# Down product of the squared-ReLU MLP by Strassen's method, in one core's decoder layer

## The chip, the cores and the metric

The kernel runs on 1 core of one Trainium2 chip. The metric is the device time of one execution in microseconds (us). TensorE (PE in the profile) multiplies matrices, VectorE (DVE), ScalarE (ACT) and GpSimd (POOL) do elementwise work, and SyncE (SP) issues transfers. TensorE runs at one of two clocks, 1.2 or 2.4 GHz; the granted clock is given as a share of the higher.

## The reference, cut

One layer on `x` of 512 tokens by 2048: a mixer (projection, sparse attention, pooling, a recurrent branch, output projection), then an MLP with 8192 hidden units, all in float32. The change is in the MLP:

```python
h = rms_norm(x, g_pre_mlp[l]) * (1.0 + scale2) + shift2
u = jax.nn.relu(h @ w_mlp_up[l])          # 512x2048 @ 2048x8192
y = (u * u) @ w_mlp_down[l]               # 512x8192 @ 8192x2048
x = x + gate2 * rms_norm(y, g_post_mlp[l])
```

`gate2` is the last of six vectors made by `silu(c) @ w_mod + b_mod`.

## The kernel before, in words

Every large matrix product is made in float32 precision from three products of float32r parts: each operand is split into `hi` (ScalarE copies it, rounding) and `lo` (the operand less `hi`, by VectorE or GpSimd), and `three` (L919 to L921) adds hi*hi, hi*lo and lo*hi in PSUM. `w_hi` and `w_lo` are rings of four slots of 128x1024, `raw` is the ring into which weights land.

**Up product (lines 1672 to 1758 on ScalarE, 2274 to 2399 on VectorE).** It is made by Strassen's method, 7 products instead of 8. The hidden units are cut into 32 units of 256; for one unit the weights are four quadrants (`unit_quad`, 4 transfers of 512 KB by SyncE, even units into `raw`, odd ones into `unit_odd`). VectorE makes four sums of quadrants a unit (`weight_sum`, S1, S3, S2, S4, 128x1024 each). For each of the 7 products of a unit ScalarE writes `w_hi` (`op_high`, L1672), VectorE `w_lo` (`op_low`, L2274), and TensorE runs 24 matmuls of 256 columns (`product`). The token side (`b_hi`, `b_lo`, seven forms B11, B21, T1, B22, T3, T2, T4) stays in SBUF. VectorE's `comb` adds the products in seven operations of 128x256, one input in PSUM: one after product 1, five after product 5, one after product 6. Each engine works through an order written out in `after_product`: after product m, that which is due for product m+4, and for m from 2 to 5 one sum of the next unit. ScalarE there also copies product 0 (`first_product`) and, after product 0 of the next unit, does the ReLU and the square of the unit just done (`finish_unit`, 128x1024 in place in one of two buffers `u_st`) and stores it to `u2_s` in HBM.

**Down product (L1682, L1683, L2301, L2304).** The 8192 keys are 64 tiles of 128. In two passes over the output's columns (1024 each), for every key tile: SyncE loads 512 KB of weights and 256 KB of `u2_s`, ScalarE and VectorE split both, and TensorE runs 8 times `three` with 512 columns into all eight PSUM banks. After the first pass VectorE copies the banks to `y2`.

**Gate.** While the first pass runs, GpSimd loads the 32 half rows of `w_mod` (512 KB each, its own DMA queue) and adds them, each times an entry of `c`, into `acc_g` (L898, L900, L902); between the passes TensorE sums over partitions.

**End.** Tile by tile of 128 tokens ScalarE sums squares, VectorE multiplies by the gate (L2494), makes 1/rms, and adds to `x1` (L2512, two halves), and SyncE stores 8 pieces of 512 KB.

GpSimd also makes `w_lo` for the projections (L837) and adds masks (L868); during the up product it has no work.

## Time and profile before

| | us |
|---|---|
| median of 3 runs | 2351.09 |
| lowest, highest | 2349.79, 2357.83 |
| the profiled execution | 2352.11 |
| its span in the trace | 2350.3 |
| mean granted TensorE clock | 0.986 |
| TensorE busy in the span | 2274.2 |

The execution that was profiled took 1.0 us more than the median, and its span is 1.8 us shorter than its time. The up product takes the span from about 968 to 1617, the down product from 1617 to 2341.5. A view by windows says how long each engine was busy in a stretch; a timeline lists the instructions of one engine; a view by line or tile gives the least, the median and the greatest duration of instructions.

### The profile page before, as it was taken

How to read it: one execution, taken by the hardware profiler on the slowest of the kernel's cores; microseconds unless marked ns; L12 is line 12 of the kernel's file. 1: busy time of each engine (PE TensorE's matmuls, PEld its weight loads, DVE VectorE, ACT ScalarE, POOL GpSimd, SP SyncE). 2: the span in 40 equal slices, each digit the busy share in tenths (PEclk: the TensorE clock that was granted, in tenths of full speed). 3: DMA queues.
4: the chain of work that ended last, by engine and by line, in shares of the span. 5: the costliest groups of instructions: out<-in, count | busy, mean ns of one | idle time of the engine just before them, and what ended most of it. 6: DMA issues, size and time to landing. Idle time of an engine off the chain costs nothing.

```text
span 2350.3 us, 33979 instructions
## 1 busy us (share of the span) xinstructions
PE 2274.2 (97%) x13060; PEld 1908.5 (81%) x13060; DVE 1447.9 (62%) x1790; ACT 895.0 (38%) x1187; POOL 554.6 (24%) x344
## 2 busy tenths in 40 slices
PE   5999999999999999989999999999999999999998
PEld 1556687888777788889999999999888888888886
DVE  6749984993247664887777777776544333333335
ACT  4334325222346322754444444444222223222222
POOL 6543334444446000000000000003999200000000
PEclk8999999999999999999999999999999999999999
DMA  8976665333232485333333333335767445444443
GB/s 309 363 290 251 226 231 138 96 93 93 87 119 79 161 318 174 125 117 135 135 134 134 134 134 134 134 134 197 236 214 224 149 153 180 146 135 146 135 123 141
DMA packets 129760, 391.21 MB, mean 166 GB/s; under 512 B 18320, under 2 KB 19984, under 8 KB 117520
## 3 DMA queue, kind: packets, MB, share of 16 engines
q1 hardware_dynamic: 115408, 347.65, 43.0%
q10 hardware_dynamic: 9664, 25.70, 2.8%
q0 software_dynamic: 4608, 16.78, 2.4%
q8 instruction: 52, 0.85, 0.1%
q14 instruction: 28, 0.23, 0.0%
HBM read 356.25 MB, written 33.57 MB: 166 GB/s over the span
## 4 chain that ended last, share of the span: by engine, by line
PE 55%; DVE 2%; issue 0%; ACT 0%; DVEq 0%; ACTq 0%
PE psum L920 19%; PE psum L919 18%; PE psum L921 18%; DVE y L2494 0%; DVE x_in L2512 0%; DVE B_raw L2377 0%; DVE w_lo L2274 0%; DVE T_lo L2361 0%; PE psum L1355 0%; ACT T_hi L1736 0%; DVE B_lo L2361 0%; DVE unit_odd L2293 0%; DVE unit_odd L2296 0%; DVEq L246 0%; ACT w_hi L1682 0%
## 5 line engine op out<-in xcount | busy, mean ns | idle before, releaser
L2301 DVE TENSOR_TENSOR w_lo<-raw,w_hi 128x1024 fp32r<-128x1024 f32 x128 | 176.1, 1375 | 425.1 <-ACT w_hi L1682 425.1
L920 PE MATMUL psum<-w_lo,uin_hi 128*128 128x512 f32 x1024 | 409.5, 400 | 0.0
L919 PE MATMUL psum<-w_hi,uin_hi 128*128 128x512 f32 x1024 | 404.6, 395 | 0.0
L921 PE MATMUL psum<-w_hi,uin_lo 128*128 128x512 f32 x1024 | 402.3, 393 | 0.0
L1682 ACT ACTIVATE w_hi<-raw 128x1024 fp32r<-128x1024 f32 x128 | 135.9, 1061 | 491.5 <-PE psum L921 476.6
L837 POOL TENSOR_TENSOR w_lo<-raw,w_hi 128x1024 fp32r<-128x1024 f32 (+1 forms) x96 | 235.1, 2455 | 355.5 <-ACT w_hi L1386 355.5
L919 PE MATMUL psum<-T_hi,w_hi 128*128 128x256 f32 x1024 | 287.9, 281 | 7.5 <-DVE u_t L2392 5.2
L920 PE MATMUL psum<-T_lo,w_hi 128*128 128x256 f32 x1024 | 287.6, 281 | 0.0
L921 PE MATMUL psum<-T_hi,w_lo 128*128 128x256 f32 x1024 | 287.5, 281 | 0.0
L1386 ACT ACTIVATE w_hi<-raw 128x1024 fp32r<-128x1024 f32 (+1 forms) x128 | 129.4, 1016 | 334.8 <-PE psum L921 293.3
L919 PE MATMUL psum<-h_hi,w_hi 128*128 128x512 f32 (+1 forms) x592 | 239.2, 404 | 14.3 <-issue 9.9
L921 PE MATMUL psum<-h_hi,w_lo 128*128 128x512 f32 (+1 forms) x592 | 236.8, 400 | 0.0
L920 PE MATMUL psum<-h_lo,w_hi 128*128 128x512 f32 (+1 forms) x592 | 236.6, 400 | 0.0
L919 PEld LDWEIGHTS psum<-w_hi,uin_hi 128*128 128x128 f32 x1024 | 192.9, 188 | 50.1
L921 PEld LDWEIGHTS psum<-w_hi,uin_lo 128*128 128x128 f32 x1024 | 192.8, 188 | 46.2
L920 PEld LDWEIGHTS psum<-w_lo,uin_hi 128*128 128x128 f32 x1024 | 192.8, 188 | 44.2
L889 POOL DMA_DIRECT2D gate_slab<-in_w_mod x32 | 19.4, 606 | 854.1 <-PE psum L921 845.2
L919 PE MATMUL psum<-B_hi,w_hi 128*128 128x256 f32 x768 | 215.9, 281 | 4.4 <-DVE w_lo L2274 2.2
L920 PE MATMUL psum<-B_lo,w_hi 128*128 128x256 f32 x768 | 215.6, 281 | 0.0
L921 PE MATMUL psum<-B_hi,w_lo 128*128 128x256 f32 x768 | 215.6, 281 | 0.0
L919 PEld LDWEIGHTS psum<-T_hi,w_hi 128*128 128x128 f32 x1024 | 193.7, 189 | 8.1 <-DVE w_lo L2274 5.4
L920 PEld LDWEIGHTS psum<-T_lo,w_hi 128*128 128x128 f32 x1024 | 193.7, 189 | 0.0
(327 smaller groups left out, 4403.9 us busy)
## 6 DMA issues: line engine op xcount, KB each, us to landing
raw<-in_w_mlp_down SPq DMA_DIRECT2D x128, 512.0 KB, 3.9
raw<-in_w_in SPq DMA_DIRECT2D x88, 512.0 KB, 3.7
mod_ring<-in_w_mod_first SPq DMA_DIRECT2D x32, 1024.0 KB, 8.8
mod_slab<-in_w_mod SPq DMA_DIRECT2D x32, 1024.0 KB, 5.1
raw<-in_w_up_units SPq DMA_DIRECT2D x64, 512.0 KB, 4.3
unit_odd<-in_w_up_units SPq DMA_DIRECT2D x64, 512.0 KB, 5.0
uin<-u_s SPq DMA_DIRECT2D x128, 256.0 KB, 4.2
raw<-in_w_out SPq DMA_DIRECT2D x32, 512.0 KB, 5.9
```

The source lines that it names most:

```text
L837: nc.gpsimd.tensor_tensor(w_lo[:, s % RING, :, 0:n], raw[:, s % RING, :, 0:n], w_hi[:, s % RING, :, 0:n].bitcast(F32), ALU.subtract).then_ ...
L889: pool.dma_start(gate_slabs[q % 2][:], w_mod_d[:, k, first:first + D // 2]).then_inc(gate_landed[q % 2], 16)
L919: nc.tensor.matmul(o, a_hi, b_hi, start=first, stop=False)
L920: nc.tensor.matmul(o, a_hi, b_lo, start=False, stop=False)
L921: return nc.tensor.matmul(o, a_lo, b_hi, start=False, stop=last)
L1386: nc.scalar.activation(hi, r, ACT.Copy).then_inc(hi_ready, 1)
L1682: nc.scalar.activation(w_hi[:, slot, :, :], raw[:, slot, :, :], ACT.Copy).then_inc(down_hi, 1)
L2301: V.tensor_tensor(w_lo[:, slot, :, :], raw[:, slot, :, :], w_hi[:, slot, :, :].bitcast(F32), ALU.subtract).then_inc(down_lo, 1)
```

## The change

1. **Down product.** 4 blocks of keys (`kb`), in each 4 blocks of columns of 512 (`c`), in each 2 halves of the keys (`j`): 32 sub-blocks `n`, each with 4 weight quadrants, four weight sums on VectorE, and 7 products of 24 matmuls of 256 columns, now with the tokens as the stationary operand. The weights stand in HBM by quadrants (`w_down_units`).
2. **Forms.** The seven forms of the squared `u` are made while the up product runs. After the square of a unit, GpSimd does four subtractions of 128x256 (T3, T1, T2, T4) in `uf`, ScalarE copies all seven forms to `f_hi` (128x1792), GpSimd subtracts for `f_lo` (128x1792), and ScalarE issues two stores to `u2f` in HBM. `u_st` and `s_tmp` have one buffer each after the first units.
3. **Loads.** For every block of keys SyncE loads 14 pieces of 1 MB of forms (7 forms, two halves) beside 8 times 4 quadrants of 512 KB.
4. **Accumulators.** A product of the two halves of keys stays in its PSUM bank; after the second half VectorE adds up the seven (`evict`, inputs 128x512 in PSUM) and from the second block of keys on adds four shared parts from SBUF to `y` (`add_part`, 128x512).
5. **Gate.** Its 32 half rows are loaded by SyncE beside slabs 72 to 87 of the projections and added by VectorE (32 operations of 128x1024) near the end of the projections; the sum over partitions is in the last projection group. GpSimd issues no transfers any more.
6. **End.** Squares of the first three blocks of columns and their product with the gate (GpSimd) come during the last block of keys; after the last product VectorE finishes two tiles of tokens at a time.

The core of the diff (names shortened to what the text below uses):

```diff
+            def forms(unit, first=False):
+                pool.wait_ge(u_sq_ready, unit + 1)
+                ch.put(nc.gpsimd.tensor_tensor(uf[:, U_T3, :], uf[:, U_B22, :], uf[:, U_B12, :], ALU.subtract))
+                loop_link(nc.gpsimd.tensor_tensor(uf[:, U_T1, :], uf[:, U_B12, :], uf[:, U_B11, :], ALU.subtract), unit, 1)
+                loop_link(nc.gpsimd.tensor_tensor(uf[:, U_T2, :], uf[:, U_B22, :], uf[:, U_T1, :], ALU.subtract), unit, 2)
+                nc.gpsimd.tensor_tensor(uf[:, U_T4, :], uf[:, U_B21, :], uf[:, U_T2, :], ALU.subtract).then_inc(f_formed, 1)
+                pool.wait_ge(f_formed, unit + 1)
+                pool.wait_ge(f_hi_ready, unit + 1)
+                if not first:
+                    pool.wait_ge(f_stored, unit * 32)
+                nc.gpsimd.tensor_tensor(f_lo[:], uf[:, U_B11:, :], f_hi[:].bitcast(F32), ALU.subtract).then_inc(f_lo_ready, 1)
...
             def finish_unit(n, i):
+                if not at_start(i) or n:
+                    act.wait_ge(f_lo_ready, unit)
+                nc.scalar.activation(uf[:, 0:QUADS, :], u, ACT.Square).then_inc(u_sq_ready, 1)
+            def forms_high(n, i):
+                act.wait_ge(f_formed, unit + 1)
+                if not at_start(i) or n:
+                    act.wait_ge(f_stored, unit * 32)
+                nc.scalar.activation(f_hi[:], uf[:, U_B11:, :], ACT.Copy).then_inc(f_hi_ready, 1)
+            def store_forms(n, i):
+                act.wait_ge(f_lo_ready, unit + 1)
+                act.wait_ge(f_hi_ready, unit + 1)
+                for hl, part in enumerate((f_hi[:].bitcast(F32), f_lo[:])):
+                    act.dma_start(u2f[:, hl, :, bass.ds(unit, 1), :], part.rearrange("p (f u) b -> p f u b", u=1)).then_inc(f_stored, 16)
...
             def after_product(n, m, i, last=False):          # ScalarE
                 if m == 0:
+                    if at_start(i) and n == 3:
+                        store_forms(1, 0)
                     finish_unit(n - 1, i)
+                if m == 3:
+                    forms_high(n - 1, i)
+                if m == 6:
+                    store_forms(n - 1, i)
...
             def comb(n, m, i):                                # VectorE
                 if m == 1:
                     dve.wait_ge(p1_ready, i * BLOCK + n + 1)
+                    elif not at_start(i) or n:
+                        dve.wait_ge(u_sq_ready, i * BLOCK + n)
...
+            def load_form(m, j, kb):
+                sp.wait_ge(op_used, kb * (DN_SUB * OPS) + (N_OPS - (2 - j) * OPS + m + 1))
...
+            def load_first_form(m, j):
+                sp.wait_ge(op_used, N_OPS - OPS + m + 1)
...
+            def after_down(n, m, kb, last=False):             # VectorE
+                c, j = divmod(n, 2)
+                if j == 1 and m:
+                    evict(c, n, m, kb, last)
+                if OPS * n + m + RING < DN_SUB * OPS:
+                    dn_low(*divmod(OPS * n + m + RING, OPS), kb)
+                elif not last:
+                    dn_low(0, OPS * n + m + RING - DN_SUB * OPS, kb + 1)
+                if m == 0:
+                    dn_sum(n, 3, kb)
+                elif m <= 3 and n + 1 < DN_SUB:
+                    dn_sum(n + 1, m - 1, kb)
+                elif m <= 3 and not last:
+                    dn_sum(0, m - 1, kb + 1)
...
+                for k in range(DN_PAIRS // 2):                # TensorE, one product
+                    a, w = divmod(TOK * k, 512)
+                    pair = DN_PAIRS // 2 * j + k
+                    for t in range(2):
+                        tok = slice(P * t, P * t + P)
+                        o = dn_bank(m)[:, TOK * t:TOK * t + TOK]
+                        last = three(o, b_hi[name][:, pair, tok], b_lo[name][:, pair, tok], w_hi[:, slot, a, w:w + TOK],
+                                     w_lo[:, slot, a, w:w + TOK], (j, k, t) == (0, 0, 0), (j, k, t) == (1, DN_PAIRS // 2 - 1, 1))
+                last.then_inc(op_used, 1)
...
+            for h in range(2):                                # VectorE, the end
+                dve.wait_ge(y2_squared, TT * c + 2 * h + 2)
+                for t in (2 * h, 2 * h + 1):
+                    ch.put(V.tensor_tensor(y_row(t, c), y_row(t, c), g2_of(c), ALU.mult))
+                for t in (2 * h, 2 * h + 1):
+                    for half in (slice(0, D // 2), slice(D // 2, D)):
+                        V.scalar_tensor_tensor(x1, y_of[h][:, t % 2, half], stat[:, 2, t:t + 1], x1, ALU.mult,
```

## Rows read from the trace of the kernel before

**Rows 1.** The page's first part: engine, busy us (share of span), instructions.

```profile
PE 2274.2 (97%) x13060; PEld 1908.5 (81%) x13060; DVE 1447.9 (62%) x1790; ACT 895.0 (38%) x1187; POOL 554.6 (24%) x344
```

**Rows 2.** Windows: stretch, length, busy us by engine, granted clock, DMA share, GB/s.

```profile
120.00:160.00 40.00, 36.97 (x276) 22.34 (x271) 18.62 (x43) 15.02 (x23) 19.91 (x12) 1.00 0.97 375
985.00:1020.00 35.00, 26.52 (x210) 25.82 (x209) 33.39 (x34) 21.49 (x28) 0.00 (x0) 0.95 0.22 69
1020.00:1617.00 597.00, 597.00 (x5078) 597.00 (x5078) 470.34 (x550) 292.17 (x306) 0.00 (x0) 1.00 0.36 134
1617.00:2341.50 724.50, 724.20 (x3108) 582.84 (x3107) 288.96 (x304) 210.28 (x285) 198.99 (x94) 1.00 0.52 169
```

**Rows 3.** One line, L919: ns least/median/greatest, first and last start us.

```profile
L919 PE MATMUL psum<-T_hi,w_hi x1024: 277/280/552, 985.7 to 1616.9; 128*128 128x256 f32 x171
L919 PE MATMUL psum<-w_hi,uin_hi x1024: 394/394/774, 1617.3 to 2340.7; 128*128 128x512 f32 x171
```

**Rows 4.** Timeline of VectorE over one up unit: start us, us, instruction, idle before.

```profile
1301.64 1.22 DVE L2274 TENSOR_TENSOR w_lo<-s_tmp,w_hi 128x1024 fp32r<-128x1024 f32 x1
1302.77 1.22 DVE L2296 TENSOR_TENSOR raw<-raw 128x1024 f32<-128x1024 f32 x1
1303.90 0.42 DVE L2399 TENSOR_TENSOR u_st<-psum,u_t 128x256 f32<-128x256 f32 x1
1305.19 2.45 DVE L2274 TENSOR_TENSOR w_lo<-raw,w_hi 128x1024 fp32r<-128x1024 f32 x2 [0.87 <-ACT w_hi L1672]
1307.93 0.42 DVE L2387 TENSOR_TENSOR u_st<-psum,p_t 128x256 f32<-128x256 f32 x1 [0.29 <-PE psum L921]
...
1321.02 0.41 DVE L2397 TENSOR_TENSOR u_st<-psum,strassen 128x256 f32<-128x256 f32 x1
1321.35 1.21 DVE L2274 TENSOR_TENSOR w_lo<-s_tmp,w_hi 128x1024 fp32r<-128x1024 f32 x1
```

**Rows 5.** Timeline of ScalarE in the same unit.

```profile
1304.10 1.06 ACT L1672 ACTIVATE w_hi<-raw 128x1024 fp32r<-128x1024 f32 x1 [3.75 <-DVE raw L2296]
1305.07 0.36 ACT L1758 ACTIVATE p_t<-psum 128x256 f32<-128x256 f32 x1
...
1307.36 1.06 ACT L1745 ACTIVATE u_st<-u_st 128x1024 f32<-128x1024 f32 x1
1308.60 0.34 ACTq L1751 DMA_DIRECT2D u_s<-u_st  x1
1309.13 1.06 ACT L1672 ACTIVATE w_hi<-raw 128x1024 fp32r<-128x1024 f32 x1 [0.71 <-ACT u_st L1745]
```

**Rows 6.** One tile, uin: a ScalarE copy of half that width.

```profile
L1683 ACT ACTIVATE uin_hi<-uin x128: 608/615/620, 1610.1 to 2320.2; 128x512 fp32r<-128x512 f32 x128
```

**Rows 7.** Timeline of VectorE near the end of the projections.

```profile
603.01 1.23 DVE L2150 TENSOR_TENSOR pool_sq<-pool_sq 128x1024 f32<-128x1024 f32 x1 [52.56 <-ACT lru_sq L1552]
604.15 3.43 DVE L2150 TENSOR_TENSOR lru_sq<-lru_sq 128x1024 f32<-128x1024 f32 x1
607.61 2.79 DVE L2150 TENSOR_TENSOR pool_sq<-pool_sq 128x512 f32<-128x512 f32 x1
```

**Rows 8.** Timeline of GpSimd in the same stretch, three subtractions in one row.

```profile
604.00 8.66 POOL L837 TENSOR_TENSOR w_lo<-raw,w_hi 128x1024 fp32r<-128x1024 f32 x3 [12.80 <-ACT w_hi L1386]
```

**Rows 9.** One line, L2198: VectorE with one input in PSUM, GpSimd at work.

```profile
L2198 DVE CUSTOM_DVE_ANT_0 probs<-psum,bm x28: 673/681/693, 694.0 to 756.8; 128x512 f32<-128x512 f32 x28
```

**Rows 10.** Lines L837 and L855: GpSimd's subtractions of three sizes.

```profile
L837 POOL TENSOR_TENSOR w_lo<-raw,w_hi x96: 523/2403/4463, 40.2 to 669.5; 128x1024 fp32r<-128x1024 f32 x88, 128x160 fp32r<-128x160 f32 x8
L855 POOL TENSOR_TENSOR k_lo<-k_t,k_hi x6: 1323/1346/1368, 700.1 to 746.4; 128x512 fp32r<-128x512 f32 x6
```

**Rows 11.** Timeline of VectorE at the end; then landing of the output's stores.

```profile
2342.05 0.68 DVE L2494 TENSOR_TENSOR y<-psum,g_bc 128x512 f32<-128x512 f32 x1
...
2344.70 2.48 DVE L2512 SCALAR_TENSOR_TENSOR x_in<-y,stat,x_in 128x1024 f32<-128x1024 f32 x2
...
DMA to landing us min/median/max: 2.6/2.7/2.8
```

More of the change, by code:

```diff
@@ L763, in _ @@
[L763 to L777 removed]
+            load_down(0, 0)
@@ new lines, in loop_link @@
+            def loop_link(instruction, unit, nth):
+                instruction.then_inc(t_chain, 1)
+                pool.wait_ge(t_chain, unit * 2 + nth)
+            forms(0, True)
+            with pool.Fori(1, UNITS) as unit:
+                forms(unit)
+            pool.wait_ge(g_landed, 48)
+            for c in range(DN_KEYS - 1):
+                pool.wait_ge(y2_squared, TT * c + TT)
+                for t in range(TT):
+                    y = y_row(t, c)
+                    nc.gpsimd.tensor_tensor(y, y, g2_of(c), ALU.mult).then_inc(y_gated, 1)
@@ L1127, in norm_sums @@
                     last.then_inc(norm_summed, 1)
+                if j == SG - 2:
+                    pe.wait_ge(gate_step, GATE_HALVES)
+                    for k in range(KD):
+                        last = nc.tensor.matmul(bank(STAGE["g10"], 2)[:, k:k + 1], acc_g[:, P * k:P * k + P], ones[:, 0:1], start=True, stop=True)
+                    last.then_inc(gate_sum, 1)
             group(G_V + 1, STAGE["g11"], tokens_out, h, after=norm_sums)
             pe.wait_ge(root_ready, 2)
+            pe.wait_ge(gate_read, 1)
             def scores_of(it):
@@ L1339, in _ @@
-            for j in range(DN_GROUP):
-                down_ready(0, j)
-                for nth, t in enumerate(((2, 0, 3, 1), (0, 2, 1, 3))[TURN_HALF]):
-                    if j == 0:
-                        pe.wait_ge(comb_ready, N_COMBS * UNITS - (6, 4, 1, 0)[nth])
-                    for half in range(2):
-                        last = down(j, t, half, j == 0, False)
-                last.then_inc(down_used, 1)
-            with pe.Fori(1, UK // DN_GROUP - 1) as i:
-                down_group(i)
@@ L1374, in _ @@
+            for n in range(DN_SUB):
+                for m in range(OPS):
+                    down(n, m, 0)
+            with pe.Fori(1, DN_KEYS) as kb:
+                for n in range(DN_SUB):
+                    for m in range(OPS):
+                        down(n, m, kb)
         @block.scalar
@@ L1829, in _ @@
[L1829 to L1843 removed]
+            y2_count = [0]
@@ L2152, in _ @@
             dve.sem_inc(branch_dve, 1)
+            for q in range(GATE_FIRST, GATE_HALVES):
+                gate_add(q)
             def head_split(hd):
```

623 lines of the change are left out of this document (357 added, 266 removed).

## The prediction, made before the changed kernel was run

> **What bounds the kernel now.** I read the page's busy shares first: TensorE is busy 2274.2 of 2350.3 us, the others far less [rows 1]. Then the windows: in the up product from 1020 to 1617 TensorE is busy all the time at the full clock, and so it is from 1617 to 2341.5, the down product (724.2 of 724.5 us) [rows 2]. VectorE is busy 79% of the first stretch (470.34 of 597 us) and 40% of the second, GpSimd idle in the first. So TensorE sets both stages, and VectorE stands close behind it in the up product, where one fifth of its time is free. What has to be asked of the change is what it takes from TensorE in the down product, and what it lays on VectorE's last fifth in the up product.
>
> **Down product, TensorE.** The 3072 matmuls of 512 columns take the 724.5 us from 1617 to 2341.5 [rows 2, 3]. The new one has 32 sub-blocks x 7 products x 24 = 5376 matmuls of 256 columns, just as many and of the same form as the up product. One up unit (168 matmuls) takes 19.71 us, from one w_lo of S1 at 1301.64 to the next at 1321.35 [rows 4]. 32 x 19.71 = 630.7 us: 93.8 us less. Stationary and moving side change roles, but both are loads of 128x128 and 256 columns as in the up product, so I take its pace.
>
> **Down product, VectorE and ScalarE.** Two sub-blocks (39.4 us) hold 14 w_lo and 8 sums of 128x1024, at 1.13 us from start to start [rows 4]: 24.9 us. To these come 7 additions with an input in PSUM and 4 from SBUF, 128x512, about 0.68 us each [rows 9, 11]: 7.5 us, and some 1 us of waits for one another. That is 33 of 39.4 us. They all fall in the second sub-block, which then has 21 us of work in 19.7; the lag of 1.5 to 3 us is inside the lead of four ring slots (three products of 2.8 us, less 2.4 us for a copy and a subtraction). No cost; without that lead it would be 16 x 1.5 = 24 us. ScalarE has 7 x 0.97 us a sub-block and doesn't count.
>
> **Up product: GpSimd's forms against VectorE.** This is the term that decides. The row where both are at work: VectorE's 128x1024 operation took 1.23 us alone, and 3.43 when GpSimd was subtracting, and one of 128x512 2.79 us [rows 7]; GpSimd's three took 8.66 us, 2.40 each and 1.4 us between for VectorE's turn [rows 8, 10]. They took strict turns: 3.43 is a whole 2.40 less the start, then 1.14. With one input in PSUM nothing of the kind shows: 28 operations within 673 and 693 ns while GpSimd added masks [rows 9]. So of a unit's VectorE work the 11 operations from SBUF (7 w_lo, 4 sums) take turns with GpSimd, and the 7 of `comb` do not. The Trainium skill says the same under SBUF — State Buffer, "Who interferes with whom", and adds that the second to come "fully blocks"; by a shared-bandwidth reading instead, the loss would be about half and the sum below would come out near the middle rival.
>
> What GpSimd does a unit: between 128x160 (523 ns at least) and 128x1024 (2403) the slope is 2.18 ns an element [rows 10]; so 0.73 us for 256 elements, four times, and 4.07 us for 1792 (in proportion to 128x1024 it would be 4.2).
>
> Now one unit worked through, from the end of VectorE's last sum S4 (time 0; 1303.99 in the trace), with the orders of the code. ScalarE: w_hi of product 3 needs that sum, ends at 1.1; the two stores of forms, which now stand here, 0.35 us each with a gap, 1.9; product 0's copy 2.2; w_hi of 4 3.2; ReLU 4.2; square 5.3; w_hi of 5 6.3 (durations and spacing from [rows 5]; the store that goes took 0.7 us behind the square). VectorE: w_lo 3 from 1.2 to 2.4, w_lo 4 from 3.3 to 4.45, the addition after product 1, which now waits for the square because `u_st` has one buffer, from 5.4 to 5.8. GpSimd: T3 5.4 to 6.1, T1 to 6.9; VectorE's w_lo 5 wants to start at 6.35, gets 6.9 to 8.05; T2 8.05 to 8.8; w_lo 6 8.8 to 9.95; T4 to 10.7; VectorE S1 and w_lo 0 of the next unit to 13.0. ScalarE copies the forms from 10.8 to 12.55 (0.17 us and 0.87 ns an element by [rows 5, 6]). f_lo takes the next turn, 13.0 to 17.1. Then VectorE: S3, w_lo 1, S2 to 20.5, the five of `comb` at 0.33 us [rows 4] to 22.2, w_lo 2 and S4 to 24.4. That is the cycle: 12.5 us of operations from SBUF, 2.4 of `comb`, 6.1 blocked by GpSimd, 3.4 waiting for ScalarE's chain. These waits are there before too (0.87 us ahead of w_lo 3 [rows 4]), and they can't be used, since S4, w_hi, copy, ReLU and square follow each other. 24.4 against 19.71 is 4.7 us a unit. TensorE then stands still about 3 us ahead of product 1 and 1 us ahead of product 2; it is no longer the bound. Forms of units 0 to 30 fall in the up product, and the first two units are made together without them in the way, so 30 units: 141 us, less 4 us that the lead of w_lo absorbs once: +137 us. Ends for the cycle: 23 us (small operations that cost 0.5 us and meet nothing) and 25.5 us (f_lo 4.5 us, the chain 0.5 us later), so +95 to +170.
>
> Where TensorE stood still for 8.5 of 35 us, from 985 to 1020, the granted clock was 0.95, that is partly 1.2 GHz [rows 2]; gaps of 3 us once a unit may bring stretches at 1.2 GHz. TensorE has 4.7 us to spare a unit by then, so I cost it at nothing; with a loss of 1 us a unit it is +30, inside the range.
>
> **Transfers.** A piece of forms is 1.05 MB, at 375 GB/s, the most the windows show [rows 2], 2.8 us. Within a block of keys: 14.7 MB of forms and 16.8 of weights in 158 us, 200 GB/s, is no bound. Bunched at the change to a new block the queue of SyncE holds 14 pieces and three units of weights; for blocks 1 to 3 the first seven are issued one sub-block earlier and all is there some us before it is wanted. For block 0 all 14 wait for the last up unit: 14 x 2.8 + the second unit's weights 5.6 + half of the third's 2.8 + two units' stores 9.8 = 57 us after product 0 of that unit, and VectorE wants that third unit about 47 us after it, with 6.5 us of lead: some 5 us of standstill, between 0 and 15. By the table of peaks in the Trainium skill's SBUF — State Buffer (HBM 358 GB/s) it would be 3 us more. The stores, 1 KB pieces, have 9 us before the next forms need their buffer: nothing.
>
> **Gate.** VectorE is idle for 52.56 us up to 603 [rows 7], and 18 of the 32 additions of 1.2 to 2.4 us fall there, 14 behind; SyncE's queue waits with them (`gate_step`), with the projections' slabs 4 behind it, loaded over 20 us ahead. Nothing, up to 5 us. GpSimd's old additions, which beside the down product were hidden, go for nothing.
>
> **End.** Before, from TensorE's last matmul (2341.5) to the end of the span 8.8 us. After: last product, two additions and their waits 1.6 us; then for each of two pairs of tiles 0.3 + 1.3 (two gate products [rows 11]) + 1.2 (1/rms) + 4 x 1.2 (L2512 [rows 11]) = 7.6 us; then 3.1 us for the last store: 19.9 us. The first pair's work can't start early, since it stands behind the last `evict` in VectorE's order. +11 us (8 to 13).
>
> **Sum.** -93.8 + 137 + 5 + 11 = +59. On the profiled run's 2352.1 that is 2411, and the median stands 1.0 below it: 2410 us.
>
> **Rivals.**
> - *Partly hidden* (faster): GpSimd's small operations fall into VectorE's waits and the chain overlaps with f_lo's block, so that only the loads add: 12.5 + 2.4 + 6.1 = 21.0 us a unit, +1.3 x 30 = +39 us, in all 2351 - 94 + 16 + 39 = 2312 us. For it: VectorE has a fifth idle. Against: the order, as worked above.
> - *Fully hidden* (faster): f_lo meets waits and `comb` alone and the cycle stays at 19.71: 2351 - 94 + 16 = 2273 us. It needs 6.1 us in a slack of 4.1; the sum speaks against it, unless a GpSimd operation holds the path for a shorter time than its record.
> - *More than the forms* (slower): above the cycle, VectorE's eviction isn't carried by the ring (+24), transfers at each block's change (+4 x 8), or the clock (+30): 2445 us and more. For it: 21 us of work in every second sub-block. Against: the average of 33 in 39.4.
> - *The saving isn't there*: matmuls of 256 columns with tokens stationary go slower than the up product's. With the forms' cost, 2500 us. Nothing in the trace speaks for it.
>
> **Chances.** Forecast 0.61 (own range 2370 to 2445), partly hidden 0.19, fully hidden 0.10, more 0.09, no saving 0.01. The range takes in the forecast and the partly hidden case from 2300 on: 2300 to 2445, and leaves out the rest. A measurement of this kernel can tell 0.3%, 7 us, from no change. Faster by more than that: fully hidden and most of partly hidden, 0.25; within it: between partly hidden and the forecast, 0.05; slower: 0.70.
>
> **What would show it.** In the up stage: the distance from one w_lo<-s_tmp to the next (24.4 against 19.7 us), VectorE operations of 5 us beside f_lo, 7 of `comb` unchanged, TensorE waiting for w_lo and no longer busy all the time. In the down stage 19.7 us a sub-block with TensorE at 100%, but for a few us in the first. After the last matmul 20 us. If the up stage still takes 19.7 us a unit, the turns between VectorE and GpSimd are what I misread; if TensorE waits in the down stage, the ring's lead or the transfers.

## The result, and the profile after

The changed kernel takes 2451.74 us, the median of four runs (2448.63 to 2454.66), against 2351.41 (2349.79 to 2357.83) for the one before in the same series: a ratio of 1.0421, 95% interval 1.0397 to 1.0445. It is 100 us slower; the prediction was 2410 with 2445 as its upper end, so the direction and the main cause, GpSimd's hold on VectorE in the up product, were right, and the size was not: in the down product and at the gate the sum had terms at nothing, or next to it, that were not. The profiled spans are 2350.3 and 2451.0 us, the mean granted clocks 0.986 and 0.973.

The page's first part, after (for before see [rows 1]): TensorE is busy for less time, by 29.5 us, in a span that is 100.7 longer.

```profile
PE 2244.7 (92%) x15364; PEld 1997.8 (82%) x15364; DVE 1910.8 (78%) x2044; ACT 976.4 (40%) x1201; POOL 661.4 (27%) x422
```

Windows of after (stretch, length, busy us by engine, granted clock, DMA share, GB/s): the last two projection groups up to the attention, the stretch of the up product of [rows 2], the down product.

```profile
599.40:710.10 110.70, 99.43 (x421) 78.92 (x422) 53.73 (x40) 30.96 (x35) 40.31 (x20) 0.92 0.51 168
1020.00:1617.00 597.00, 524.75 (x4231) 510.01 (x4229) 526.86 (x465) 277.57 (x281) 221.01 (x125) 0.99 0.47 164
1751.80:2429.70 677.90, 655.23 (x5376) 654.40 (x5376) 531.83 (x513) 254.62 (x270) 34.71 (x17) 0.98 0.50 190
```

The first of them in the kernel before, where TensorE never stops:

```profile
596.10:687.80 91.70, 91.70 (x391) 72.98 (x390) 26.17 (x20) 30.96 (x35) 40.19 (x19) 1.00 0.28 86
```

In the up stretch TensorE is idle 72 of 597 us, where it had no gap [rows 2]. Where each stage begins, by the first matmul with that stage's operands, gives the ledger of the spans:

| stretch | before | after | difference | forecast |
|---|---|---|---|---|
| start to the last two projection groups | 596.1 | 599.4 | +3.3 | 0 |
| these two groups, up to the attention | 91.7 | 110.7 | +19.0 | 0 (up to 5) |
| attention to the up product | 279.8 | 279.8 | 0 | 0 |
| up product, with its start | 649.7 | 762.0 | +112.2 | +137 |
| down product | 724.2 | 677.9 | -46.3 | -93.8 + 5 |
| after the last matmul | 8.8 | 21.3 | +12.5 | +11 |

They add up to the 100.7, but for rounding; where the last matmul ends is known to some 0.3 us. The first line says nothing: in the kernels below this stretch ended between 592.5 and 604.0, at 596.2 in one with the gate's additions and at 597.3 in the one without. Inside the down product the 32 sub-blocks of 168 matmuls, from first matmul to first matmul, take 20.16 us each, but for three pairs: 0 and 1 (21.75, 38.60), 15 and 16 (24.65, 22.36), 23 and 24 (24.64, 21.73). So the 677.9 us are 32 x 19.71 = 630.7, and 14.4 for the 0.45 us more of each sub-block, 20.0 for the first pair, 12.7 for the other two.

VectorE over one up unit of after (start us, us, instruction, idle before and what ended it; lines are left out at the dots). Beside [rows 4] one sees the sum S3 (L2417) take 5.10 us instead of 1.2, and four short waits:

```profile
1299.00 1.76 DVE L2399 TENSOR_TENSOR w_lo<-raw,w_hi 128x1024 fp32r<-128x1024 f32 x1
1300.69 1.75 DVE L2415 TENSOR_TENSOR s_tmp<-unit_odd 128x1024 f32<-128x1024 f32 x1
1302.37 1.21 DVE L2399 TENSOR_TENSOR w_lo<-unit_odd,w_hi 128x1024 fp32r<-128x1024 f32 x1
1303.50 5.10 DVE L2417 TENSOR_TENSOR unit_odd<-unit_odd 128x1024 f32<-128x1024 f32 x1
...
1314.85 0.42 DVE L2611 TENSOR_TENSOR u_st<-psum,u_t 128x256 f32<-128x256 f32 x1
1316.14 1.23 DVE L2399 TENSOR_TENSOR w_lo<-unit_odd,w_hi 128x1024 fp32r<-128x1024 f32 x1 [0.87 <-ACT w_hi L1728]
1317.80 1.23 DVE L2399 TENSOR_TENSOR w_lo<-unit_odd,w_hi 128x1024 fp32r<-128x1024 f32 x1 [0.44 <-ACT w_hi L1728]
1319.91 0.42 DVE L2599 TENSOR_TENSOR u_st<-psum,p_t 128x256 f32<-128x256 f32 x1 [0.89 <-ACT uf L1792]
1320.79 3.29 DVE L2399 TENSOR_TENSOR w_lo<-unit_odd,w_hi 128x1024 fp32r<-128x1024 f32 x2 [0.46 <-ACT w_hi L1728]
1324.01 1.75 DVE L2415 TENSOR_TENSOR s_tmp<-raw 128x1024 f32<-128x1024 f32 x1
```

GpSimd in the same unit: `f_lo` (L981) starts 0.1 us ahead of S3 and holds it for its own 4.12 us; the four small differences stand beside the last two `w_lo` and S1.

```profile
1303.40 4.12 POOL L981 TENSOR_TENSOR f_lo<-uf,f_hi 128x1792 f32<-128x1792 f32 x1 [2.04 <-ACT f_hi L1800]
1319.89 0.74 POOL L973 TENSOR_TENSOR uf<-uf 128x256 f32<-128x256 f32 x1 [12.37 <-ACT uf L1792]
1320.58 0.74 POOL L974 TENSOR_TENSOR uf<-uf 128x256 f32<-128x256 f32 x1
1321.40 1.60 POOL L975 TENSOR_TENSOR uf<-uf 128x256 f32<-128x256 f32 x1
1323.08 1.60 POOL L976 TENSOR_TENSOR uf<-uf 128x256 f32<-128x256 f32 x1
```

From S1 (1300.69) to S1 (1324.01) is 23.32 us. TensorE's waits on the page, part 5 (matmuls and their count, busy us and ns of one, then the idle time before them and what ended most of it): they are for the up product's `w_lo`.

```profile
L1010 PE MATMUL psum<-T_parts,w_hi 128*128 128x256 f32 x1024 | 291.8, 285 | 34.0 <-DVE w_lo L2399 26.4
...
L1010 PE MATMUL psum<-B_parts,w_hi 128*128 128x256 f32 x768 | 223.8, 291 | 57.2 <-DVE w_lo L2399 54.9
```

### The profile page after: what moved, and what is told of

It is laid out like the page before. It is cut to its first block, busy times and chain, and to the rows that moved or that the text cites. A ratio compares the mean times of both kernels' runs of the same rounds, so it can differ in the third digit from the quotient of the medians.

```text
span 2451.0 us, 39441 instructions
## 1 busy us (share of the span) xinstructions
PE 2244.7 (92%) x15364; PEld 1997.8 (82%) x15364; DVE 1910.8 (78%) x2044; ACT 976.4 (40%) x1201; POOL 661.4 (27%) x422
## 4 chain that ended last, share of the span: by engine, by line
PE 25%; DVE 13%; issue 13%; ACT 4%; DMA 2%; ACTq 2%; DVEq 0%; POOL 0%; POOLq 0%
PE psum L1010 8%; PE psum L1011 8%; PE psum L1012 8%; DVE w_lo L2399 3%; ACT w_hi L1728 2%; DVE s_tmp L2415 2%; DMA u2f<-f_lo 2%; ACTq L1808 1%; ACT u_st L1788 1%; DVE unit_odd L2423 1%; DVE unit_odd L2417 1%; DVE unit_odd L2420 1%; DVE w_lo L2430 1%; DVE raw L2420 1%; DVE raw L2423 1%
## 5 line engine op out<-in xcount | busy, mean ns | idle before, releaser
L1010 PE MATMUL psum<-T_parts,w_hi 128*128 128x256 f32 x1024 | 291.8, 285 | 34.0 <-DVE w_lo L2399 26.4
L1010 PE MATMUL psum<-w_hi,T_parts 128*128 128x256 f32 x1024 | 289.3, 283 | 3.1 <-DVE w_lo L2430 3.1
L1012 PE MATMUL psum<-w_hi,T_parts 128*128 128x256 f32 x1024 | 289.6, 283 | 0.0
L1011 PE MATMUL psum<-w_lo,T_parts 128*128 128x256 f32 x1024 | 289.6, 283 | 0.0
L1011 PE MATMUL psum<-T_parts,w_hi 128*128 128x256 f32 x1024 | 288.2, 281 | 0.0
L1012 PE MATMUL psum<-T_parts,w_lo 128*128 128x256 f32 x1024 | 288.1, 281 | 0.0
L1010 PE MATMUL psum<-B_parts,w_hi 128*128 128x256 f32 x768 | 223.8, 291 | 57.2 <-DVE w_lo L2399 54.9
L1010 PE MATMUL psum<-w_hi,B_parts 128*128 128x256 f32 x768 | 220.3, 287 | 22.4 <-DVE w_lo L2430 13.7
L1010 PEld LDWEIGHTS psum<-T_parts,w_hi 128*128 128x128 f32 x1024 | 194.0, 189 | 40.7 <-DVE w_lo L2399 31.9
L1012 PE MATMUL psum<-w_hi,B_parts 128*128 128x256 f32 x768 | 220.1, 287 | 0.0
L1011 PE MATMUL psum<-w_lo,B_parts 128*128 128x256 f32 x768 | 220.0, 286 | 0.0
L1011 PE MATMUL psum<-B_parts,w_hi 128*128 128x256 f32 x768 | 217.6, 283 | 0.0
L1012 PE MATMUL psum<-B_parts,w_lo 128*128 128x256 f32 x768 | 217.4, 283 | 0.0
L1010 PEld LDWEIGHTS psum<-w_hi,T_parts 128*128 128x128 f32 x1024 | 194.2, 190 | 3.3 <-DVE w_lo L2430 3.3
L1011 PEld LDWEIGHTS psum<-T_parts,w_hi 128*128 128x128 f32 x1024 | 194.2, 190 | 0.0
## 6 DMA issues: line engine op xcount, KB each, us to landing
T_parts<-u2f SPq DMA_DIRECT2D x32, 1024.0 KB, 13.9
```

The source lines that it names most:

```text
L1010: nc.tensor.matmul(o, a_hi, b_hi, start=first, stop=False)
L1011: nc.tensor.matmul(o, a_hi, b_lo, start=False, stop=False)
L1012: return nc.tensor.matmul(o, a_lo, b_hi, start=False, stop=last)
```

## The experiments

Twelve kernels ran. Where a total is of one run, the argument goes by the stages of its trace, since the kernel before, run again beside these kernels, took from 2352 to 2367 us. Ratios are to those runs, with a median of 2358.97 or 2359.17 us, and not to the 2351.41 above.

**1. Is it the turns between GpSimd and VectorE?** The theory of the prediction against one in which ScalarE's chain sets the unit's length.

```diff
-                nc.gpsimd.tensor_tensor(f_lo[:], uf[:, U_B11:, :], f_hi[:].bitcast(F32), ALU.subtract).then_inc(f_lo_ready, 1)
+                nc.gpsimd.memset(f_lo[:], 0.0).then_inc(f_lo_ready, 1)
-            with pool.Fori(1, UNITS) as unit:
+            for unit in range(1, UNITS):
```

> Changed kernel, but GpSimd's subtraction that makes f_lo in the up product is a memset of the same 128x1792 (so f_lo is zero: the low parts of the forms are left out of the down product); its four small subtractions stay. It reads nothing from SBUF, and keeps every wait. Theory A (VectorE's operations with two SBUF inputs and GpSimd's reads take strict turns): the changed kernel's unit of 23.3 us loses f_lo's 4.1 us and falls to 19.7 to 20.2 us, TensorE's own pace; VectorE's 5.1 us operation is 1.2 us again; 95 to 110 us less than the changed kernel, about 2345 us. Theory B (the unit is long because ScalarE, VectorE and GpSimd hand the forms from one to the next, whatever GpSimd's operation reads): the unit stays above 22 us, since only the 2 us that a memset is shorter go, and only if they are on the chain.

GpSimd's loop over units is written out as well; GpSimd isn't the bound in the changed kernel (in the unit above it waits 12.37 us for ScalarE's square), so I take the effect for that of `f_lo`.

The total was 2341.75 us. The up product fell from 762.0 to 656.2 us, the median unit from 23.32 to 19.91. VectorE and GpSimd while the fill ran: S3 starts 0.44 us ahead of it, runs beside it and takes 1.21 us, and the `w_lo` that starts 1.19 us after the fill, and before its end, takes 1.23.

```profile
1316.33 1.21 DVE L2417 TENSOR_TENSOR raw<-raw 128x1024 f32<-128x1024 f32 x1
1317.96 1.23 DVE L2399 TENSOR_TENSOR w_lo<-raw,w_hi 128x1024 fp32r<-128x1024 f32 x1 [0.42 <-ACT w_hi L1728]
...
1316.77 1.60 POOL L981 MEMSET f_lo<- 128x1792 f32 x1 [2.58 <-issue]
```

In the changed kernel GpSimd was first by 0.1 us, so the order of starts could have been the difference. It isn't: in seven earlier units of this trace, those with the fill from 1080 to 1197 us, the fill starts 0.15 to 0.29 us ahead of S3, and S3 takes 1.21 us all the same.

ScalarE's chain, its copies and its stores are all still there, and so are VectorE's short waits for them (0.87, 0.43, 0.89 and 0.46 us). So `f_lo`'s hold on VectorE was what made the unit longer. A fill is also 2.5 us shorter than the subtraction, but the unit fell by 3.4. With the hold gone the chain's waits cost nothing: TensorE is busy 590.76 of the 597 us from 1020. The small differences, still read from SBUF, still cost turns (0.75, 0.75, 1.60, 1.60 us), also for nothing.

**2. The same sums on VectorE.** If turns are the cause, the way out is to pay the sums themselves. The two stores of a unit are also issued apart here, the first after product 4 in ScalarE's order and the second after product 1 of the next unit, so that they no longer stand between S4 and the square; this kernel changes both things at once.

```diff
-                nc.gpsimd.tensor_tensor(f_lo[:], ...)                       # and the four of 128x256
+            def form_sums(unit):                                            # VectorE, after product 1 of the next unit
+                V.tensor_tensor(uf[:, U_T1, :], uf[:, U_B12, :], uf[:, U_B11, :], ALU.subtract).then_inc(t_chain, 1)
+                ...
+            def form_low(unit, piece, first=False):                         # 4 forms after product 6, 3 after product 0
+                V.tensor_tensor(f_lo[:, part, :], uf[:, U_B11 + part.start:U_B11 + part.stop, :],
+                                f_hi[:, part, :].bitcast(F32), ALU.subtract).then_inc(f_lo_ready, 1)
```

> Changed kernel, all work on the forms by VectorE (four subtractions of 128x256 behind the addition of product 1; f_lo in two pieces, where VectorE waits for ScalarE's w_hi), GpSimd idle in the up product, f_hi and f_lo stored apart and ScalarE's stores out of the chain from S4 to the square. Theory A (turns with GpSimd set the 23.3 us): VectorE's work is 12.5 + 2.4 + 3.5 = 18.4 us a unit, part of it in waits of 3.4 us, and the unit falls to 19.7 to 20.5 us: up product 650 to 675 us instead of 762. Theory B (what sets it is the amount of work for the forms wherever it is done): above 21.5 us. In all about 2345 us by A, which the kernel before would still beat or equal.

2340.18 us (2332.72 to 2348.07), a ratio of 0.9904 (0.9869 to 0.9939) to the kernel before: some 1% faster. The up product takes 657.7 us. The two parts of `f_lo` now fill the places where VectorE waited for `w_hi`:

```profile
1314.77 1.21 DVE L2656 TENSOR_TENSOR f_lo<-uf,f_hi 128x1024 f32<-128x1024 f32 x1
1315.90 1.22 DVE L2416 TENSOR_TENSOR w_lo<-unit_odd,w_hi 128x1024 fp32r<-128x1024 f32 x1
1317.04 0.95 DVE L2656 TENSOR_TENSOR f_lo<-uf,f_hi 128x768 f32<-128x768 f32 x1
1317.91 1.22 DVE L2416 TENSOR_TENSOR w_lo<-unit_odd,w_hi 128x1024 fp32r<-128x1024 f32 x1
```

Of the window from 1020 to 1617 VectorE is now busy 561.73 us and TensorE 589.87. The 2.16 us of `f_lo` on VectorE are dearer to that engine than nothing, and far cheaper than 4.12 us of GpSimd that stop it. This also answers what the waits are worth: here the operations put into them were free, while in the changed kernel GpSimd's `f_lo` held VectorE outside them.

**3. The gate.** First without it (the vector `gate2` keeps only its bias):

```diff
-                if GATE_AT <= s < GATE_AT + GATE_HALVES // 2:
-                    load_gate(2 * (s - GATE_AT))
-                    load_gate(2 * (s - GATE_AT) + 1)
...
-                    V.scalar_tensor_tensor(acc, gate_slabs[q % 2][:], c_act[:, k:k + 1], acc, ALU.mult, ALU.add).then_inc(gate_step, 1)
+                    dve.sem_inc(gate_step, 1)
```

> Changed kernel without the gate's 32 loads and 32 additions near the end of the projections (the accumulator is zero, so the gate vector is only its bias: that part of the result is left out). Theory A (VectorE's additions, paced by loads at 7.2 us a pair, run until 658.7 us and hold up v_lo and with it the last projection group): the 11.7 us gap of TensorE and the low clock beside it go, the attention starts at 688 again instead of 710 us, 22 us less, about 2430 us. Theory B (the projection stage is slower for another reason, such as the moved tensors or weight slabs that land later): most of the 22 us stay.

The total was 2434.60 us, and the stretch of 110.7 us took 98.4; the first theory had the whole 22 us in the additions, and that was too much. 12.3 of the 19.0 are loads and additions. The other 6.7 are the sum over partitions, moved here from the middle of the down product: its 32 matmuls take 4.0 us in this trace (683.4 to 687.4), and the clock is at the lower level for 6.8 us from 686.5. Where the 12.3 come from shows VectorE's timeline of the changed kernel: `v_lo`, for which TensorE waits, stands behind the last addition, and these come at the pace of SyncE's loads, each waiting for its own.

```profile
647.41 4.25 DVE L2261 SCALAR_TENSOR_TENSOR acc_g<-gate_slab,c_act,acc_g 128x1024 f32<-128x1024 f32 x2 [1.56 <-DMA gate_slab<-in_w_mod]
654.45 1.56 DVE L2261 SCALAR_TENSOR_TENSOR acc_g<-gate_slab,c_act,acc_g 128x1024 f32<-128x1024 f32 x1 [2.78 <-DMA gate_slab<-in_w_mod]
657.49 1.29 DVE L2261 SCALAR_TENSOR_TENSOR acc_g<-gate_slab,c_act,acc_g 128x1024 f32<-128x1024 f32 x1 [1.49 <-DMA gate_slab<-in_w_mod]
658.69 2.48 DVE L2150 TENSOR_TENSOR v_lo<-psum,v_hi 128x512 fp32r<-128x512 f32 x4
```

The loads wait in turn for the additions: there are two buffers, and the load at 643.31 was issued as the addition that freed its buffer ended, at 643.28; a load lands after 4.4 us in the median. Before, that `v_lo` started at 642.24. TensorE then stands still for 11.3 us (its next matmul, the first that needs the banks which `v_lo` frees, is at 661.33), and in the 17 us from 655 its clock is 0.65. The view of waits gives this gap no cause ("issue"), so it is the two kernels of this section that show it. The second kernel moves the loads to slabs 72 to 83, 88, 89, 92 and 93 and the last 8 additions behind `v_lo`:

```diff
-            for q in range(GATE_FIRST, GATE_HALVES):
+            for q in range(GATE_FIRST, 24):
                 gate_add(q)
...
             head_split(1)
+            for q in range(26, GATE_HALVES):
+                gate_add(q)
             dve.wait_ge(gate_sum, 1)
```

> Changed kernel with the last eight of the gate's half rows loaded beside slabs 88, 89, 92 and 93, and added behind v_lo instead of ahead of it. Theory A (the 11.7 us standstill of TensorE is v_lo waiting behind the additions): it goes, with the low clock beside it; from the first matmul of the last-but-one projection group to the attention 98 to 101 us instead of 110.7, the rest being the sum over partitions that was moved there. Theory B (loads and additions hold the weight slabs back in SyncE's queue): the standstill comes back at a later slab and the stretch stays above 106 us.

101.2 us instead of 110.7 (in all 2433.92), and the gap is gone: 600 to 660 of this kernel, TensorE busy throughout.

```profile
600.00:660.00 60.00, 60.00 (x256) 47.64 (x255) 38.67 (x27) 16.34 (x20) 27.75 (x11) 1.00 0.51 175
```

**4. The two pairs of slow sub-blocks at 15/16 and 23/24.** They are where the third and the fourth block of keys begin: 14 pieces of forms arrive (408 GB/s in the 10 us from 2091), and TensorE's loop over `kb` jumps back. At the second block (7 and 8), where the loop is entered, nothing is slow. The changed kernel's wait has no engine and no transfer as its end:

```profile
PE psum L1010 <- issue: 8.6, 2, 4.3
```

(waited for: us in total, times, longest). The loop was written out on TensorE alone:

```diff
-            with pe.Fori(1, DN_KEYS) as kb:
+            for kb in range(1, DN_KEYS):
```

> Changed kernel with TensorE's loop over blocks of keys 1 to 3 written out, so that its program has no jump there. Theory A (the two standstills of 4.6 us ahead of blocks 2 and 3, which wait for nothing in the profile, are the jump back to a loop of 2688 instructions): both are gone, and 9 to 14 us with the clock that fell behind them. Theory B (they are instructions that land late because seven form loads of 1 MB are under way): they stay, perhaps ahead of block 1 too.

The total was 2440.84 us. Both pairs fell to 20.16 us a sub-block, the down product to 666.6 us, in spite of a first pair that was 1.2 us longer. From 1850 to 2400 TensorE is now never idle, first line this kernel, second the changed one:

```profile
1850.00:2400.00 550.00, 550.00 (x4585) 550.00 (x4585) 447.23 (x436) 214.18 (x229) 14.40 (x8) 1.00 0.50 187
```

```profile
1850.00:2400.00 550.00, 541.35 (x4480) 540.95 (x4479) 436.59 (x432) 209.60 (x220) 1.06 (x1) 0.99 0.49 183
```

The transfers are the same in both (from 2087 to 2107 and from 2250 to 2270 this kernel moves 408 and 409 GB/s, with TensorE busy all the time), so it was the jump. A jump back alone is not enough, though. In the up product TensorE also runs in a loop, of four units (672 matmuls where this one has 1344), and the kernel before jumps back there six times without a gap (597.00 of 597 us busy [rows 2]). The loads of instructions tell the two apart (queue q8 of the trace, pieces of 16 KB). In the changed kernel there is none from 1174 to 1756 us, while the loop of the up product runs. In the down product one comes about every 15 us, and around the standstill from 2094.6 to 2098.9 four come close together, at 2090.4, 2095.9, 2101.8 and 2108.2. Written out, they keep their even distance there too (2078.2, 2093.7, 2108.4). So TensorE stood still, it seems, until instructions at the loop's start had been loaded again. No run changes the length of the loop alone, and none has this jump without the burst of forms beside it.

**5. The pace of 20.16 us.** Two kernels. In the first the two token tiles are the outer loop, so that twelve matmuls in a row, not three, go to the same half of a bank:

```diff
-                for k in range(DN_PAIRS // 2):
-                    ...
-                    for t in range(2):
+                for t in range(2):
+                    for k in range(DN_PAIRS // 2):
```

> Changed kernel, but each product of the down stage runs its two blocks of 128 tokens one after the other (4 key tiles each) instead of in turns, so that TensorE changes the half of the PSUM bank once a product instead of 7 times. Theory A (the pace of 0.120 us a matmul against the up product's 0.117 comes from changing the PSUM half): a sub-block falls from 20.16 to about 19.75 us, 13 us less in 32. Theory B (it comes from the roles: tokens stationary, weights moving): it stays 20.16 us.

Sub-blocks stayed at 20.16 us, the down product at 678.5, the total was 2458.74. In the second the roles of the operands are exchanged:

```diff
-                        tok = slice(P * t, P * t + P)
+                        col = slice(w + P * t, w + P * t + P)
...
-                        last = three(o, b_hi[name][:, pair, tok], b_lo[name][:, pair, tok], w_hi[:, slot, a, w:w + TOK],
-                                     w_lo[:, slot, a, w:w + TOK], ...)
+                        last = three(o, w_hi[:, slot, a, col], w_lo[:, slot, a, col], b_hi[name][:, pair, :],
+                                     b_lo[name][:, pair, :], ...)
```

> The changed kernel with the two roles of each matmul of the down product exchanged: a 128x128 piece of the weights is now held by TensorE and the 256 tokens of the form stream past it, as the up product does it; the number, size and order of the matmuls, the waits and the transfers stay. (What comes out of the down product is a transposed arrangement, so its result isn't the product.) Theory A, the slower pace of the down product (20.16 us for a sub-block of 168 matmuls, 0.1200 us each, against 0.1173 in the up product) comes from which operand is held: undisturbed sub-blocks fall to about 19.7 us, and the down product from 678 to about 664. Theory B, it comes from something beside the matmuls that both versions share (the transfers, VectorE's additions, the waits at each product's start): undisturbed sub-blocks stay at 20.16 us and the total within 5 us of 2452.

2437.11 us, the down product 670.5: sub-blocks of 19.93 in the first three blocks of keys, 19.71 in the last. Matmuls recorded in 180 and in 80 us, this kernel and then the changed one:

```profile
1900.00:2080.00 180.00, 180.00 (x1519) 180.00 (x1518) 145.43 (x144) 68.32 (x68) 0.00 (x0) 1.00 0.58 222
2300.00:2380.00 80.00, 80.00 (x684) 80.00 (x683) 67.07 (x68) 36.39 (x48) 0.00 (x0) 1.00 0.32 115
```

```profile
1900.00:2080.00 180.00, 180.00 (x1502) 180.00 (x1501) 141.87 (x138) 67.90 (x67) 0.00 (x0) 1.00 0.56 212
2300.00:2380.00 80.00, 80.00 (x669) 80.00 (x668) 65.61 (x66) 35.36 (x46) 0.00 (x0) 1.00 0.29 106
```

TensorE is busy all the time in all four; only the matmuls come closer together, 117 instead of 120 ns in the last block. So half of the 0.45 us, and in the last block all of it, goes with which operand is held. With the tokens held the pace was 120.0 ns in every undisturbed sub-block of all the kernels here.

The other half is not of the roles. With the weights held there are two paces, 117.3 and 118.7 ns (19.71 and 19.93 or 19.94 us for 168 matmuls), and the same work takes either. The two versions of experiment 7 that load all bytes differ only in the order of the loads for the down product; the up unit takes 19.71 us in the trace of the first and 19.94 in that of the second. It is 19.71 before [rows 4] and 19.94 in experiments 1 and 2, and in this kernel it changes at the second jump back. The load on the transfers doesn't sort them: from 1800 to 1890 this kernel moves 125 GB/s at the slower pace, the kernel before 133 from 1200 to 1600 at the faster. What chooses between the two stays open, and so does why a held tile of tokens costs 1.3 to 2.7 ns a matmul more.

**6. The first pair of sub-blocks, 60.4 us instead of 40.3.** TensorE waits there, in the changed kernel, for `w_lo` (line of the waits from 1745 to 1840: us in total, times, longest):

```profile
PE psum L1010 <- DVE w_lo L2430: 16.8, 3, 10.9
```

Behind that stands ScalarE, first ahead of `f_hi` and then ahead of the first `part`, both times for the stores of forms (its timeline):

```profile
1780.50 1.70 ACT L1800 ACTIVATE f_hi<-uf 128x1792 fp32r<-128x1792 f32 x1 [14.24 <-DMA u2f<-f_lo]
...
1799.11 0.60 ACT L1871 ACTIVATE part<-psum 128x512 f32<-128x512 f32 x1 [10.55 <-DMA u2f<-f_lo]
```

Is it the order of the queue? SyncE waits for each unit's stores before it loads a piece that contains it:

```diff
-            for m in range(2, OPS):
+            for m in range(2, 5):
+                load_first_form(m, 0)
+            sp.wait_ge(f_stored, 2 * 16 * (UNITS - 1))
+            for m in range(5, OPS):
                 load_first_form(m, 0)
-            for m in range(OPS):
+            for m in range(2):
+                load_first_form(m, 1)
+            sp.wait_ge(f_stored, 2 * 16 * UNITS)
+            for m in range(2, OPS):
                 load_first_form(m, 1)
```

> Changed kernel, with SyncE holding back the form loads of the first block of keys: three of the fourteen behind the wait for unit 30's two stores, and five of them behind the wait for unit 31's. Theory A (ScalarE stands 14.2 and 10.5 us for stores that are queued behind 14 MB of form loads, and TensorE 11.2 and 3.4 us with it): these waits shrink to a few us, and of the 20 us that sub-blocks 0 and 1 take too long (21.75 and 38.6 for 20.16 each) at least 12 go. Theory B (the first block's 14 MB are late by themselves, as the transfer part of the prediction has it): the standstill only moves to the held-back forms, sub-blocks 0 to 2 together stay within 5 us of 80.5 us.

No gain: 61.6 us for the pair, 2454.33 in all. ScalarE's waits for stores fell to 2.2 and 4.3 us, and TensorE now waited for the forms themselves (its waits in this kernel, 1745 to 1840):

```profile
PE psum L1015 <- DVE w_lo L2435: 7.2, 3, 3.9
PE psum L1015 <- issue: 5.7, 1, 5.7
PE psum L1015 <- DMA T_parts<-u2f: 4.9, 1, 4.9
```

Is it the number of bytes? Half of them left out:

```diff
-                sp.dma_start(b_all[dn_tile(m)][:, :, half * j:half * j + half, :].bitcast(F32),
-                             u2f[:, :, FORMS.index(DN_FORM[m]), half * j:half * j + half, :]).then_inc(form_landed[m][j], 16)
+                sp.dma_start(b_all[dn_tile(m)][:, 0:1, half * j:half * j + half, :].bitcast(F32),
+                             u2f[:, 0:1, FORMS.index(DN_FORM[m]), half * j:half * j + half, :]).then_inc(form_landed[m][j], 16)
```

> The changed kernel with half the bytes in the 14 form loads of the down product's first block: only the rounded parts are loaded, 7 instead of 14 MB; the low parts keep what the tiles held before, so the product of this block lacks its true low parts. The waits, the order of the transfers and the matmuls stay. Theory A, the standstill at the change of stage (sub-blocks 0 and 1 together 60.4 us against 40.3 undisturbed) is the time of the bytes: sub-blocks 0 and 1 fall to 45 to 50 us together, and the total to about 2440. Theory B, it is the chain of the last two units (their forms, the stores, then the loads that wait for them), whatever is behind it: they stay at 56 to 61 us, the total at 2448 to 2455.

53.2 us (2440.06 in all), between the two theories: 7 MB are worth 7.2 of the 20 us. `f_hi` still waited 12.8 us for the store of the unit before it.

**7. The three mends in one.** Sums by VectorE (2), gate late (3), no loop on TensorE in the down product (4).

> The three edits together: forms by VectorE, last gate additions behind v_lo, TensorE's loop over blocks of keys written out. If the causes add up: up product 650 to 675 us (762), projections 10 us less, down stage 667 us (678), so 2451 - 100 - 10 - 11 = about 2325 us, 1% faster than the kernel before. If they are one cause seen at three places, the sum is worth clearly less than its parts, above 2345 us.

2318.12 us (2316.51 to 2322.9), a ratio of 0.9826 (0.9793 to 0.9859): 1.7% faster than the kernel before. Up product 650.4 us (some 6 of the 7.3 less than in experiment 2 are the faster of the two paces, 28 units at 0.23), down 663.5, the gate's stretch 99.9, after the last matmul 20.4. In it the order of experiment 6 was tried again, since the last stores come earlier with the sums on VectorE:

> The version with three mends (sums by VectorE, no loop on TensorE in the down product, last gate additions behind the rope stage's), and in it the loads of the first block's forms reordered: the three that need only unit 28's stores first, then those that hold units 29 and 30. Theory A, with the sums by VectorE the last stores come early enough that the order now pays: sub-blocks 0 and 1 fall from 58.5 us together to 50 to 54, total 2310 to 2315, ratio to the kernel before 0.980. Theory B, the bytes set it: 57 to 61 us together, total within 4 us of 2318.

2320.8 us (2313.14 to 2327.75), ratio 0.9829 (0.9788 to 0.987); the first three sub-blocks took 26.9, 31.1 and 20.9, together 0.3 us more than without. The order isn't it. Then the half bytes again, in this version:

> The version with three mends (2318 us) and in it only the rounded parts of the first block's forms loaded (7 instead of 14 MB; the product of this block lacks its true low parts). In the trace of the three-mended version ScalarE's copy of the first sum stands 17.8 us behind the last unit's stores, which travel behind the form loads. Theory A, bytes ahead of the last stores are all of it: sub-blocks 0 and 1 fall from 58.5 us together to 45 or less, total about 2305. Theory B, half of the loads removed gives back a part only, as in the changed kernel (7 us of 20), since the chain from the last unit through its two stores to the copy remains: 49 to 54 us, total 2309 to 2313.

Here the pair took 44.7 us instead of 58.5, as the first theory had it: 13.9 of the 18.2 us. The total of the one run was 2297.68 us. ScalarE's wait for the last stores, with all bytes and then with half:

```profile
ACT part L1886 <- DMA u2f<-f_lo: 17.8, 1, 17.8
```

```profile
ACT part L1886 <- DMA u2f<-f_lo: 4.6, 1, 4.6
```

So the last stores land later the more bytes of loads are on the way beside them. Where the sums are on VectorE, half of the bytes are three quarters of the standstill; with the forms on GpSimd they are a third, and the rest I could not separate (the chain from one unit's store to the next unit's `f_hi` is my reading; no run takes it away alone).

## Why the prediction was right or wrong

**Turns (right).** The order of the unit came out as worked: S3 held for the length of `f_lo`, `w_lo` and S1 held by the small ones, `comb` with its inputs from PSUM unchanged at 0.41 us, waits for ScalarE ahead of product 1. `f_lo` took 4.12 us against 4.07 estimated. Experiment 1 shows that this makes the unit longer: with `f_lo`'s reads gone and all else of the chain in place, TensorE set the pace again.

**Size of the up term (over by 25 us).** 23.3 us a unit against 24.4. Two sizes in it were too large. The time for which GpSimd holds VectorE is 5.4 us a unit, read from the timeline (3.9 at S3, 1.0 and 0.5 at `w_lo` and S1), not 6.1: two of the small ones fell beside a `comb` and a wait. And the waits for ScalarE are 2.7 us (0.87, 0.44, 0.89, 0.46), not 3.4. That is 1.4 us less; VectorE's own operations took 0.3 more, so the cycle is 1.1 shorter. The bound of 23 us had this case.

**Partly and fully hidden (rightly not chosen).** The 21.0 us of the first needed the waits to overlap with `f_lo`. They are filled in experiment 2, not here, since `f_lo` waits for `f_hi`, which comes later in ScalarE's order.

**More than the forms (its number came true, its causes did not).** The measured time is above this rival's 2445 us, but it had the excess in the eviction, which cost nothing, in the transfers at each block's change, where only block 0 stood still for them, and in the clock of the up product, which stayed at the higher level from 1195.8 to 1752.2 us.

**The saving of the down product (wrong, by the most).** The step "I take its pace" failed: 20.16 us with the tokens held instead of 19.71, +14.4 us; the rival that named it had a chance of 0.01 and a price of 90 us, and no small form of it stood in the range. Half of this is the roles; the other half is that 19.71 was the faster of two paces (experiment 5), which one row could not show. The back jump of TensorE's loop was not thought of: +12.7. At the change to block 0 the forecast was 5 us of standstill, 0 to 15; it is 20.0. The sum of bytes there was taken as a queue that ends in time for VectorE's first use, and the step left out that ScalarE, in its order, stands behind the last two units' stores, that these land later beside the loads, and that TensorE's clock goes down with such a gap (it was at the lower level for 13.7 us around the one that ended at 1787.5).

**Evictions (right).** Sub-blocks with and without them take the same 20.16 us.

**Gate (wrong).** "Nothing, up to 5 us" cost 19.0. VectorE's idle 52.56 us [rows 7] were there and were used, but with two buffers the additions wait for loads and the loads for additions, about 6.9 us a pair (14 pairs from 553.3 to 650.5), where VectorE's own work is 2.6 a pair. So the last of them ended at 658.8, and what they then delayed was `v_lo`, not the weight slabs that the prediction looked at. The sum over partitions was not costed at all where it moved to. What it cost before is in the old down product (3072 matmuls at the undisturbed pace of 233.3 ns are 716.7 us, of 724.2), and the forecast counted that as saved within the 724.5.

**End (right).** +12.5 against +11.

**Clock (wrong in kind, small).** It was costed at nothing in the up product, and it did cost nothing there: the clock stayed at the higher level in spite of TensorE's gaps (busy for 490.5 of the 556.4 us from 1195.8). It was not costed at the gate and at the two kinds of gap in the down product, where the slow restart is part of the price: each gap of 4.3 us cost 6.4.

In sum: up -25, pace +14, jumps +13, first pair +15, gate +19, end +1.5, early noise +3: +41 beyond the forecast of +59. That the miss is no larger is luck: the up term was 25 us too large, and without this error the forecast would have been 66 us short.

## What to carry to other kernels

Before work is moved to an idle GpSimd, lay its operations beside VectorE's in time: where both read two inputs from SBUF, nearly the whole of GpSimd's duration was added to VectorE's here (3.9 of 4.1 us), and the same sums on VectorE itself took half of that. A term that is costed at nothing because an engine is idle needs the pace of whatever feeds it, and the name of what stands behind it in that engine's order. When a forecast rests on a pace read from one trace of another stage, a per cent or two belongs in the range, for the operands' roles and for a pace that differs from trace to trace: over 5376 matmuls 2.3% was 14 us.

## What the runs showed of the hardware

- GpSimd's subtraction of 128x1792 held VectorE's sum for 3.9 of 4.1 us (S3 5.10 us instead of 1.21); GpSimd's fill of the same tile, which reads nothing, took 1.60 us beside a VectorE sum of 1.21, whichever started first. The Trainium skill says it so in SBUF — State Buffer, "Who interferes with whom": a VectorE instruction with two SBUF inputs contends with a GpSimd instruction that reads SBUF, not with one that only writes it. The trace agrees with both halves.
- The jump back of TensorE's loop over 1344 matmuls: 4.3 to 4.5 us without any matmul in every kernel that kept it, 6.1 to 6.7 us with the restart in the changed kernel; nothing when written out. The jumps back of a loop of 672 matmuls: no gap, and no load of instructions while it ran (none in 582 us, against one of 16 KB every 15 us in the longer loop).
- Matmuls of 256 columns against a held tile of tokens came every 120.0 ns; against a held tile of weights every 117.3 or every 118.7 ns, and the same up product had the one in one trace and the other in the next, all at the full clock.
- Stores of 0.9 MB landed after 6.3 us in the median, and one after 26.6 us, with seven loads of 1 MB issued in the 7 us ahead of it and five more while it was on its way.
- Loads of forms and weights moved 408 GB/s in the 20 us from 1923 of the changed kernel, with TensorE busy all the time.
